# A depthwise convolution as sixteen 32x32 products on four PSUM banks, with q/k products two heads ahead and reordered first loads, in a bidirectional mLSTM block

## The edit

- The convolution uses 32x32 diagonal blocks: an item now covers the four blocks of a head (k and q) in 512 columns, with 5 taps x 16 products, into four banks. There are 4 instead of 8 convolution items a head, and 20 items instead of 24. Host-side weights and biases are rolled to match.
- ScalarE takes the four banks of an item as four lanes, in steps i, i, i+1 and i+2, and each is given back when it has been read.
- qkpre is split into qpre and kpre, so that q and k are held at the same time. Head 1 is done wholly in head 0's backward pass; of heads 2 and 3, 8 of the 16 Q items are done in the forward pass two heads before (every other step), the rest in the backward pass of the head before. The products of the pooling branch (u_unit) are spread over the forward pass of head 2 and both passes of head 3.
- At the start: 8 instead of 4 buffers for x, constants in two pieces, 14 of 20 items under the x loads, V products from step 3, wut and mixb loaded at step 8, wog later.

```diff
-    NI = 6 * NG
+    NI = 5 * NG
...
-    def q2(c0, g):
-        return [("Q", c0, g), ("Q", c0 + 1, g)]
-
-    def k_first(after_k):
-        o = q2(2, 0)
-        for g in range(1, NG):
-            o += q2(2, g) + [("C", 2, g - 1)]
-        o += after_k
-        return o
-
-    items = k_first(q2(0, 0) + [("C", 2, NG - 1)])
-    for g in range(1, NG):
-        items += q2(0, g)
-    items += [("C", 0, g) for g in range(NG)]
-    items0 = k_first([("C", 2, NG - 1)] + q2(0, 0))
-    for g in range(1, NG):
-        items0 += q2(0, g) + [("C", 0, g - 1)]
-    items0 += [("C", 0, NG - 1)]
-    item_at = [{u: k for k, u in enumerate(o)} for o in (items0, items)]
-    in_step = {i if i < NT else NT + 2 * (i - NT) + 1: i for i in range(NI)}
-    step_of = {k: i for i, k in in_step.items()}
-    UNDER = {5: 1, 6: 1, 9: 1, 10: 1, 11: 1, 13: 1, 14: 1, 15: 1}
+    def q4(g):
+        return [("Q", ci, g) for ci in (2, 3, 0, 1)]
+
+    def conv(g):
+        return [("C", 0, g)]
+
+    def needs(g):
+        return sorted({g, min(g + 1, NG - 1), max(g - 1, 0)})
+
+    order_x = q4(0) + q4(1) + conv(0) + q4(2) + conv(1) + q4(3) + conv(2) + conv(3)
+    order_o = [("Q", ci, g) for a in (0, 2) for c0 in (2, 0) for g in (a, a + 1) for ci in (c0, c0 + 1)] + [u for g in range(NG - 1, -1, -1) for u in conv(g)]
+    order_b = q4(3) + q4(2) + conv(3) + q4(1) + conv(2) + q4(0) + conv(1) + conv(0)
+    order_f = q4(3) + q4(2) + q4(1)[:2] + conv(3) + q4(1)[2:] + conv(2) + q4(0) + conv(1) + conv(0)
+    BACK_ALL = (0, 1, 2, 3, 3, 4, 4, 5, 6, 6, 7, 7, 8, 9, 9, 10, 10, 11, 12, 14)
+    BACK = (0, 1, 2, 3, 4, 6, 6, 7, 8, 9, 11, 14)
+    AHEAD = 2 * NG
+    U_AHEAD, U_BACK = 8, 14
+    U_FWD = (4, 5, 6, 7, 9, 10, 11, 12, 14, 15)
+    UNDER = {4: 1, 5: 1, 6: 1, 7: 1, 8: 1, 9: 1, 10: 1, 11: 1, 12: 2, 13: 1, 14: 1, 15: 2}
     K0 = sum(UNDER.values())
+    V0_AT = {t: [0, 1, 2] if t == 3 else [t - 1] for t in range(3, NT)}
+
+    def order_of(H):
+        return order_x if H == 0 else (order_o, order_b, order_f, order_f)[H % NH]
 
     def item_of(H, k):
-        return (items0 if H % NH == 0 else items)[k]
+        return order_of(H)[k]
 
     def n_item(H, u):
-        return H * NI + item_at[0 if H % NH == 0 else 1][u]
-
-    V_AT = {t: 3 + t // 2 for t in range(NT)}
-    U_AT = {3: 1, 4: 1, 5: 1, 6: 2, 7: 1, 8: 2, 9: 1, 10: 2, 11: 2, 12: 2, 13: 2, 14: 2, 15: 2, 16: 3}
-    G_AT = NT // 2 + 3
-
-    slot_of = {2: 0, 3: 1, 0: 0, 1: 1}
-    Q_LAST = item_at[1][("Q", 1, NG - 1)] + 1
-    K_LAST = item_at[1][("Q", 3, NG - 1)] + 1
-    W_AT = (0, step_of[Q_LAST - 1] - NT + 1)
+        return H * NI + order_of(H).index(u)
+
+    def last_q(H, half):
+        return max(n_item(H, u) for u in order_of(H) if u[0] == "Q" and u[1] // 2 == half) + 1
+
+    def back_items(P, i):
+        if P % NH == 0:
+            return [k for k in range(NI) if BACK_ALL[k] == i]
+        if P % NH < NH - 1:
+            return [AHEAD + j for j in range(NI - AHEAD) if BACK[j] == i]
+        return []
+
+    def ahead_items(P, t):
+        return [t // 2] if P % NH < NH - 2 and t % 2 == 1 else []
+
+    def u_step(P, s):
+        if P % NH == NH - 2:
+            return [(s - NT) // 2] if s >= NT and s % 2 == 1 else []
+        if P % NH == NH - 1:
+            if s < NT:
+                return [U_AHEAD + s] if s < U_BACK else []
+            return [U_AHEAD + U_BACK + U_FWD.index(s - NT)] if s - NT in U_FWD else []
+        return []
+
+    V_AT = {0: 3, 1: 3, 2: 4, 3: 4, 4: 5, 5: 5, 6: 5, 7: 6, 8: 6, 9: 7, 10: 7, 11: 7, 12: 8, 13: 8, 14: 9, 15: 9}
+    U_AT = {3: 1, 4: 1, 5: 1, 6: 2, 7: 1, 8: 1, 9: 1, 10: 2, 11: 2, 12: 2, 13: 2, 14: 1, 15: 2, 16: 1}
+    G_AT = 9
+    K_AT = {3: 0, 6: 1, 10: 2, 13: 3}
...
+        qpre = tile(es, "qpre", [2, S + 4], BF16)
...
-            qkpre = tile(st, "qkpre", [2, S + 4], BF16)
+            kpre = tile(st, "kpre", [2, S + 4], BF16)
...
-            diag = tile(st, "diag", [4, 5, 64], BF16)
+            diag = tile(st, "diag", [4, 5, 32], BF16)
...
-            xin = tile(st, "xin", [4, 1024])
+            xin0 = tile(st, "xin0", [4, 1024])
+        with contextlib.ExitStack() as st:
+            pad(st, "padb3", 16928)
+            xin4 = tile(st, "xin4", [4, 1024])
...
-        RINGS = {"under": (ps_u0, ps_u1), "first": (ps_u0, ps_u1, ps_b, ps_nc), "out": (ps_u0, ps_u1),
-                 "end": (ps_u0, ps_u1, ps_nb, ps_nc), "back": (ps_u0, ps_u1, ps_nb, ps_nc), "ahead": (ps_u0, ps_u1)}
+        RINGS = {"begin": (ps_u0, ps_u1, ps_na, ps_nb), "out": (ps_u0, ps_u1), "late": (ps_u0, ps_u1, ps_s, ps_p),
+                 "end": (ps_nb, ps_nc, ps_b, ps_na), "back": (ps_u0, ps_u1, ps_nb, ps_nc), "ahead": (ps_u0, ps_u1)}
         out_slots = [t for t in sorted(U_AT) for _ in range(U_AT[t])]
 
         def stage_of(H, k):
             if H == 0:
-                return "under" if k < K0 else "first"
+                return "begin"
             if H % NH == 0:
-                return "out" if out_slots[k] < NT else "end"
-            return "back" if step_of[k] < NT else "ahead"
+                return "end" if out_slots[k] == NT else "out" if item_of(H, k)[0] == "Q" else "late"
+            return "ahead" if H % NH > 1 and k < AHEAD else "back"
+
+        N_LANES = {"Q": 1, "C": 4}
+        under_slots = [t for t in sorted(UNDER) for _ in range(UNDER[t])]
+
+        def lane_places(H, k):
+            c = item_of(H, k)[0] == "C"
+            if H == 0 and k >= K0:
+                return [("first", 0, k)] * (4 if c else 1)
+            if H == 0:
+                t = under_slots[k]
+                late = ("x", 0, t + 1) if t + 1 < NT else ("first", 0, K0)
+                return [("x", 0, t)] * 2 + [late] * 2 if c else [("x", 0, t)]
+            if H % NH == 0:
+                t, sq = out_slots[k], H // NH - 1
+                late = ("o", sq, t if out_slots[min(k + 1, NI - 1)] == t else t + 1)
+                return [("o", sq, t)] * 2 + [late] * 2 if c else [("o", sq, t)]
+            if H % NH > 1 and k < AHEAD:
+                return [("f", H - 2, 2 * k + 1)]
+            i = BACK_ALL[k] if H % NH == 1 else BACK[k - AHEAD]
+            return [("b", H - 1, min(i + d, NT - 1)) for d in ((0, 0, 1, 2) if c else (0,))]
+
+        lane_lists = {}
+        for H in range(NSEQ * NH):
+            for k in range(NI):
+                for lane, at_ in enumerate(lane_places(H, k)):
+                    lane_lists.setdefault(at_, []).append((H, k, lane))
+        lane_order = [("x", 0, t) for t in range(NT)] + [("first", 0, k) for k in range(K0, NI)]
+        for sq in range(NSEQ):
+            for P in range(sq * NH, sq * NH + NH):
+                lane_order += [("b", P, i) for i in range(NT)] + [("f", P, t) for t in range(NT)]
+            lane_order += [("o", sq, t) for t in range(NT + 1)]
+        lane_out = {u: j + 1 for j, u in enumerate(u for at_ in lane_order for u in lane_lists.get(at_, []))}
+
+        def item_out(H, k):
+            return max(lane_out[(H, k, j)] for j in range(N_LANES[item_of(H, k)[0]]))
+
+        def unit_out(H, u):
+            return item_out(H, order_of(H).index(u))
+
+        def head_out(H):
+            return max(item_out(H, k) for k in range(NI))
 
         item_banks, item_free, used, at_ = [], [], {}, (None, 0)
         for H in range(NSEQ * NH):
@@ -317,15 +388,13 @@
                 if at_[0] != st_:
                     at_ = (st_, 0)
                 ring = RINGS[st_[1]]
-                mine = [(at_[1] + j) % len(ring) for j in range(1 if item_of(H, k)[0] == "Q" else 2)]
+                mine = [ring[(at_[1] + j) % len(ring)] for j in range(N_LANES[item_of(H, k)[0]])]
                 at_ = (st_, at_[1] + len(mine))
-                mine = [ring[j] for j in mine]
-                names = [id(b) for b in mine]
                 item_banks.append(mine)
-                item_free.append(max(used.get(m, 0) for m in names))
-                for m in names:
-                    used[m] = H * NI + k + 1
-        first_end = next(k for k in range(NI) if stage_of(NH, k) == "end") if NSEQ > 1 else NI
+                item_free.append(max(used.get(id(b), 0) for b in mine))
+                for j, b in enumerate(mine):
+                    used[id(b)] = lane_out[(H, k, j)]
+        first_late = order_o.index(("C", 0, NG - 1))
...
+        qk_pre = (qpre[:, 0], qpre[:, 1], kpre[:, 0], kpre[:, 1])
+        LANES = ((2, 0, 0), (3, 1, 1), (0, 2, 2), (1, 3, 3))
...
             def load_x(sq, t):
-                n = sq * NT + t
-                if n >= 4:
-                    e.wait_ge(v_xn, n - 3)
-                e.dma_start(out=xin[:, t % 4, :], in_=x_d[sq, t * 128:(t + 1) * 128, :]).then_inc(x_ld[t % 4], 16)
+                if t >= 8:
+                    e.wait_ge(v_xn, t - 7)
+                e.dma_start(out=xin_at(t), in_=x_d[sq, t * 128:(t + 1) * 128, :]).then_inc(x_ld[t % 8], 16)
...
-                    e.dma_start(out=cst[:, 0:512], in_=cst_d[:, 0:512]).then_inc(c_in[0], 16)
```

(266 more changed lines are left out.)

21 lines of the change are left out of this document (5 added, 16 removed).

## What the kernel has to compute

```python
h = rms_norm(x, norm_pre_g)
proj = jnp.einsum('bsd,de->bse', h, w_in)
u_a, z_a, q, k, v, o, z_b, gates, g_a, g_b = jnp.split(proj, split_points, axis=-1)
...                                         # pooling branch: windows 2/4/8/16, linear map, SiLU gate
qk = jax.nn.silu(centred_depthwise_conv(jnp.concatenate([q, k], axis=-1), conv_qk_w, conv_qk_b))   # 5 taps
q, k = jnp.split(qk, 2, axis=-1)
h_fwd = mlstm_direction(qh, kh, vh, i_pre[0], f_pre[0])        # 4 heads of 256, chunks of 128
h_bwd = flip(mlstm_direction(flip(qh), flip(kh), flip(vh), flip(i_pre[1]), flip(f_pre[1])))
hb = h_fwd + h_bwd
hb = hb * lax.rsqrt(jnp.mean(hb * hb, axis=-1, keepdims=True) + EPS)
y_b = hb * mlstm_norm_g * jax.nn.sigmoid(o) * jax.nn.silu(z_b)
merged = sigmoid(g_a + b_merge[0]) * (y_a @ w_proj_pool) + sigmoid(g_b + b_merge[1]) * (y_b @ w_proj_mlstm)
return x + rms_norm(merged @ w_out, norm_post_g)
```

## The kernel as it stood

| | |
|---|---|
| time, median of 3 runs | 1723.79 us (1722.25 to 1724.28) |
| the profiled execution's own time | 1726.96 us |
| its span, slowest core | 1724.3 us |
| granted TensorE clock of the cores | 0.986 to 0.994 |
| TensorE busy | 1630.8 us (95%) |
| VectorE busy | 801.4 us (46%) |
| ScalarE busy | 748.3 us (43%) |
| GpSimd busy | 370.6 us (21%) |
| TensorE's share of the chain that ended last | 91% |
| last load of x on that chain ends; first product of the first pass | 52.74 us; 99.83 us |
| eight products of 512 columns, start to next start | 1.73 us |
| one Silu of a convolution bank (L847) | 684 ns |
| TensorE's waits for the Silu into qkt, and of L562 for the casts into qkpre | 11.7 us, 6.5 us |
| convolution products (L562), of 64x64 | 1280 in all, 372 ns and more each in the records, overlapping |

### One profiled run, no edit

The page is one execution under the profiler, slowest core; times in us unless marked ns, Lnnn a source line. Parts: engine busy times, 40 slices in busy tenths (PEclk is TensorE's granted clock), DMA queues, the critical chain, the costliest instruction groups (busy, mean ns, idle before and its releaser), DMA issues.

```text
span 1724.3 us, 33884 instructions; the slowest of 8 cores (1713.6 to 1725.3 us)
## 1 busy us (share of the span) xinstructions
PE 1630.8 (95%) x10166; PEld 862.5 (50%) x10354; DVE 801.4 (46%) x2078; ACT 748.3 (43%) x1649; POOL 370.6 (21%) x589
## 2 busy tenths in 40 slices
PE   4889999999999999999988899999999999999998
PEld 3445555555555444444443455555565554444443
DVE  4336748475464322222434584664736542111246
ACT  4665555645443233333344555555554421111123
POOL 3202203031131123332111030221302211222221
PEclk9999999999999999999999999999999999999998
DMA  7932322224021534343963322241230160212247
GB/s 193 187 78 49 70 39 44 38 57 81 14 38 25 110 80 88 97 91 81 259 200 99 65 41 45 43 70 21 61 58 13 34 99 4 49 28 46 41 159 240
DMA packets 121006, 135.25 MB, mean 78 GB/s; under 512 B 91136, under 2 KB 99456, under 8 KB 116608
## 3 DMA queue, kind: packets, MB, share of 16 engines
q0 software_dynamic: 9504, 53.22, 17.7%
q1 hardware_dynamic: 111328, 79.86, 17.3%
HBM read 142.22 MB, written 23.07 MB: 96 GB/s over the span
## 4 chain that ended last, share of the span: by engine, by line
PE 91%; issue 3%; DMA 2%; ACT 2%; DVE 1%; DVEq 0%; POOL 0%; SPq 0%; ACTq 0%; POOLq 0%
PE ps_b L495 26%; PE ps_u L495 26%; PE ps_n L495 19%; PE ps_p L495 8%; PE ps_s L495 7%; PE ps_u L562 4%; DMA xT<-x_ch 1%; ACT qkt L847 1%; DMA xin<-x 1%; DMA cst<-consts 1%; PE ps_n L762 1%; PE ps_n L512 0%; ACT qkpre L882 0%; ACT L847 0%; DVE sp L1221 0%
## 5 line engine op out<-in xcount | busy, mean ns | idle before, releaser
L495 PE MATMUL ps_b<-wog,xT 128*128 128x512 bf16 x972 | 233.0, 379 | 3.2
L1196 DVE SCALAR_TENSOR_TENSOR cst<-cst,gx,ps_p 128x512 f32<-128x512 f32 x168 | 125.3, 746 | 169.8 <-PE ps_p L495 169.2
L1442 POOL TENSOR_SCALAR cbf<-cst,gx 128x512 bf16<-128x512 f32 x120 | 98.2, 818 | 279.9 <-DVE cst L1196 276.7
L1490 POOL TENSOR_TENSOR mgT<-tA,tB 128x512 bf16<-128x512 f32 x64 | 80.9, 1264 | 342.0 <-DVE tB L1323 342.0
L495 PEld LDWEIGHTS ps_b<-wog,xT 128*128 128x128 bf16 x1024 | 99.2, 98 | 95.8 <-issue 1.7
L495 PE MATMUL ps_u<-xT,wqk 128*128 128x512 bf16 x505 | 124.7, 387 | 13.5 <-ACT qkt L847 11.0
L847 ACT ACTIVATE tmp<-ps_n,rr 128x256 f32<-128x256 f32 x128 | 60.6, 473 | 146.4 <-DVE rr L1278 146.4
L495 PE MATMUL ps_n<-xT,wqk 128*128 128x512 bf16 x459 | 109.8, 379 | 1.5
L495 PE MATMUL ps_b<-wv,xT 128*128 128x256 bf16 x768 | 99.5, 273 | 0.0
L847 ACT ACTIVATE tgs<-ps_b 128x256 f32<-128x256 f32 x256 | 84.2, 381 | 29.2 <-PE ps_b L495 26.2
L847 ACT ACTIVATE qkt<-ps_u,par 128x512 bf16<-128x512 f32 x118 | 74.7, 684 | 39.0 <-PE ps_u L562 37.5
(11 more groups left out here) (264 smaller groups left out, 2995.4 us busy)
## 6 DMA issues: line engine op xcount, KB each, us to landing
xin<-x SPq DMA_DIRECT2D x32, 512.0 KB, 4.6
w<-w POOLq DMA_DIRECT2D x16, 1024.0 KB, 10.6
ybT<-x SPq DMA_DIRECT2D x32, 512.0 KB, 6.6
wog<-w_og POOLq DMA_DIRECT2D x8, 1024.0 KB, 10.4
y<-yo SPq DMA_DIRECT2D x16, 512.0 KB, 4.2
y<-ybT SPq DMA_DIRECT2D x15, 512.0 KB, 4.0
wv<-w_v POOLq DMA_DIRECT2D x8, 544.0 KB, 6.1
wqk<-w_k POOLq DMA_DIRECT2D x8, 512.0 KB, 7.0
```

Of the source, the lines that this page charges most:

```text
L495: ins = e.matmul(out, l, r, start=(i == 0), stop=(i == n - 1))
L1196: e.scalar_tensor_tensor(cst32[:, n % 2, :, :], cst32[:, (n - 1) % 2, :, :], gxs(GK, 0 if fwd else 1, H % NH, i), src, ALU.mult, ALU.add). ...
L1442: e.tensor_scalar(cbf[:, (t + 1) % 2, :, 0:256], cst32[:, m % 2, :, :], gxs(GS, 0, h, t + 1), 1.0, ALU.mult, ALU.mult).then_inc(g_cf, 1)
L1490: e.tensor_tensor(mgT[:, oc, g * 512:(g + 1) * 512], tA[:, k, :], tB[:, k, :], ALU.add).then_inc(g_mg, 1)
```

## Timing with the edit

Run time went up by 1.4%.

The changed kernel takes 1743.88 us (median; 1741.64 in its fastest run) against 1724.09 for the kernel before: 1.0144 of it, 95% interval 1.0107 to 1.0182. It is slower by about 20 us.

A forecast was written before the change was run, and what follows sets the result against it. The prediction took TensorE to bound the kernel wherever the change acts; 21 us from convolutions plus 15 at the start minus 2 for waits made 34 us saved, 1690 us, range 1664 to 1716.

The forecast's parts named there:

- the last term of the sum: Waits of TensorE on ScalarE: 5 us lost behind convolutions, some 3 us of waits falling away, 2 us lost net.
- TensorE bounds the kernel wherever the change acts: Whole kernel: TensorE is 95% busy and holds the chain for 91% of the span; only the start differs.
- A convolution item costs 2.4 us: Convolutions: 80 products at about 25 ns a pair plus 0.4 us; 0.65 us saved on each of 32, 21 us.
- A q/k product behind a convolution waits for one Silu: Directly behind a convolution holding all four banks: a 0.68 us Silu and handover, some 12 times; 5 us with back-to-back last convolutions.
- The waits to be saved from: TensorE's waits on Silu and casts: of 18 us, some 3 were to fall away.
- The start gives 15 us beyond the convolutions: Start: more q/k products under the x loads, 6 items instead of 16 behind the last x tile; 15 us saved.
- the transposes of k set the end: End of the start: the gates' chain and the transposes of k then set it; no separate size given.
- The strongest way to the other side: Convolutions: 50 ns a pair makes an item 4.4 us; 44 us lost, 13 gained at the start, 1755 us; slower 0.08.

## Looking back

### Why the prediction was wrong

The forecast was 1690 us, faster. The measured time is 1743.88, slower by 1.44%. The step that failed is the last term of the sum, 2 us net for all waits of TensorE on ScalarE, with nothing at all for the steps that lost their item. The cause of the measured time is the order of the work: **the convolutions gave about 49 us of TensorE time back, and new waits of TensorE on ScalarE, with the lower clock that came with them, took more than that.** Two causes were shown by runs. A convolution now holds all four banks of the ring, and in head 0's two backward passes q/k products and the next convolution want them at once: giving the twenty items of these passes other steps, with nothing else changed, took the time from 1743.9 to 1726.1 us. And the backward passes of heads 1 and 2 now have steps with no item in them, whose length is a round trip of V through ScalarE: 15 us of useless products put into twenty such steps did not lengthen the kernel (1722.3 us, against 1726.1 without, both with the items of head 1 moved as above). So nearly all of those 15 us is TensorE time that nothing uses.

An estimate by stage puts sizes to this, with 1.73 us for each q/k item and each item of the pooling branch, and 1.52 and 1.45 us for a convolution before and after. By that work core 0 should have taken about 51 us less, and it took 17 more: 68 us are lost. Some 30 stand in head 0's two backward passes, some 28 in the four backward passes of heads 1 and 2, which should each be 7.2 us shorter and are 0.1 us shorter, and about 10 in all other stages together.

Point by point:

- *TensorE bounds the kernel wherever the change acts.* Right for the kernel before: with 41 us of convolution products left out of it and its order kept, it took 1691.3 us, 33 less. It did not carry over to the changed kernel, and here the argument broke: it priced the change as if every pass stayed as full as it was, which left 2 us for the waits and nothing for the steps without an item. TensorE's idle time was 1.9 us in head 0's backward pass of the second sequence and became 12.8; in head 1's it went from 0.3 to 5.7.
- *A convolution item costs 2.4 us, since a pair of instructions costs 25 ns however little it streams.* Wrong, by 0.9 us to the cautious side. One tap of sixteen 32x32 products follows the other in 0.22 us, 13.5 ns a product, and an item took about 1.5 us. The 25 ns were read from two products on the whole array; products on different tiles did not keep that distance: in the timeline of one item, eight start at 220.65 us and the other eight of the tap at 220.68. The Trainium skill (TensorE: Matmul & The Clock Gate, sections "The mechanism" and "Measured speedup vs the span model") says that products on different tiles overlap and start a few ns apart, and reports 10.6 times for sixteen of them; the trace agrees in kind, with 0.03 us between those two groups of eight and a whole tap in the time of one full product. The Trainium skill also states, on the same page, a floor of about 25 ns from start to start for small products (section "Wait — 56ns, not 53.3ns?"); here, across tiles, 13.5 ns was measured. With 1.5 us an item the sum would have been 28 us more hopeful, further from the result: two errors of opposite sign.
- *A q/k product behind a convolution waits for one Silu, 5 us in all; 2 us lost net.* The mechanism was named, and its size was missed: 5 us were allowed for all of it, less than its own twelve waits of 0.68 us come to (8.2), and moving the items away from the held banks gave 18 us back. The waits to be saved from were also counted short: 11.7 us for Silus and 6.5 for casts are the longest row of each, and a second row of each holds 5.5 and 3.2 more. In all, waits for the Silus rose on core 0 from 17.8 us, in 12 waits, to 39.6 in 21. A product behind a convolution waits not for one Silu of 0.68 us but for the convolution to drain, for ScalarE to come to it, at times for a table load of 1.28 us, then the Silu (2.44 us in the example), and the products that want the third and fourth bank wait for the next steps of ScalarE's queue (1.80 us each). Head 0's two backward passes grew by 44 us where their added q/k items account for 14. Letting ScalarE read all four banks at once is no way out: it shortened the second of these passes from 55.6 to 48.9 us, left the first at 58.8, lengthened the backward passes of heads 1 and 2 from 43 to 44 us to 47 to 48.5, and the kernel took 1749.3 us.
- *Steps that have lost their item* were not in the sum at all. Before, each of the 16 steps of a backward pass had one. The changed kernel puts 12 items into the backward passes of heads 1 and 2 and leaves 5 of the 16 steps without any, and the passes did not get shorter by what was taken out: head 1's backward pass lost four q/k items (eight products, 1.73 us each) and went from 43.6 to 43.4 us. TensorE's waits for V's cast in the backward passes went from nothing to 18.7 us. Head 3's forward pass lost six items of the pooling branch, 1.73 us each and 10.4 in all, and fell by 7.3.
- *The start gives 15 us beyond the convolutions.* It gave 8.8 in all on core 0, of which the four convolution items fewer account for 6. The last x tile was transposed at 65.98 us instead of 60.38, behind 14 items instead of 8, which left six items for the 30 us up to the first backward pass. They could not fill them: the last two convolutions stand back to back on the same four banks, and the pass needs the transposed k of the last of them. TensorE's timeline there, core 0:

```profile
82.62 0.42 PE L636 MATMUL ps_u<-kpre,diag 32*32 32x512 bf16 x8
...
87.18 0.62 PE L636 MATMUL ps_u<-kpre,diag 32*32 32x512 bf16 x8 [3.65 <-ACT qkt L921]
...
87.56 0.67 PE L636 MATMUL ps_u<-kpre,diag 32*32 32x512 bf16 x8
...
87.98 0.67 PE L636 MATMUL ps_u<-kpre,diag 32*32 32x512 bf16 x8
...
88.41 0.67 PE L636 MATMUL ps_u<-kpre,diag 32*32 32x512 bf16 x8
...
92.27 1.01 PE L567 MATMUL ps_b<-ybT 128*128 128x256 bf16 x4 [2.73 <-ACT qkt L921]
```

  Silus of a whole convolution are waited for twice (3.65 and 2.73 us), and the chain then goes through a transposing DMA of 2.49 us. That the transposes of k set the end was forecast rightly; the time that the last convolutions need to get there was not counted.
- *The strongest way to the other side was that 80 small products cost 50 ns a pair.* It did not happen. The other side came by way of the term that had been put at 2 us, and of the steps without an item.

The clock. After the 3.65 us of idle time above, the taps start 0.38 to 0.43 us apart instead of 0.22: the granted clock there is 0.50 (87.18 to 90 us), which is 1.2 GHz, the lower of its two levels. In the profiled execution the first backward pass of head 0 took 69.0 us on core 6, at a granted clock of 0.77, 60.4 to 60.6 on the cores 1 to 5, at 0.94, and 58.8 on core 0, at 0.97, with the same instructions. So part of the loss is clock. It is not an independent cause as far as the runs show: with most of the bank waits moved away and the same instructions, the first of these passes went from 0.97 to 1.00 and the second from 0.90 to 0.96, and of the 19.6 us that the two gave back on core 0, 8.3 were busy time of the same products. No run changed the clock alone. The Trainium skill (TensorE: Matmul & The Clock Gate, section "A second HAM failure mode: psum-queue depth-cycling") tells of products that go round a set of banks and pause between groups so often that the clock swings and throughput falls; the trace agrees, with a granted clock of 1.00 in the second of these passes before and 0.90 after.

What stays open. How the loss splits between banks, empty steps and clock was not measured term by term, and the estimate above goes by stage only. No run put useful work back into the empty steps, and the kernel with the items moved off the banks is still 0.17% slower than the one before, so about 50 us of relieved TensorE time is not cashed in there. In its trace TensorE idles 123.5 us, against 90.6 before: 5.6 to 7.5 us in each backward pass of heads 0 to 2 (before 0.3 to 1.9), 1.7 in each of head 3 (before 0.3), while the start (30.3, before 33.7) and the output stage of the first sequence (16.0, before 14.6) are much as they were. Whether shorter Silus alone would free the banks in time was not measured. The new first loads were not run by themselves; only the trace speaks for them.

### What to carry to other kernels

When products become cheaper in a kernel that is 95% busy on TensorE, do not subtract their time: ask for each step what now stands between a product and the result it waits for, and how many banks are left for what comes next. A convolution that fills the whole ring of banks makes any product behind it that needs one of them wait for ScalarE, whatever TensorE could do; place the consumers of a bank a step after it is given back. A step stripped of its filler is as long as its round trip between engines, so work taken out of it earned next to nothing here; put something else in.

### What the runs showed of the hardware

- Sixteen 32x32 products of 512 columns on sixteen different tiles, four streams of different data into each quarter of the rows, take 0.22 us together, as one product on the whole array does (0.216 us); that is 13.5 ns a pair of LDWEIGHTS and MATMUL, below the 25 ns that two small products on the whole array take.
- Twenty added groups of four products of 448 columns, placed in idle time of TensorE, left the time as it was, to within 0.2% (1722.3 us, and 1726.1 without them).
- After 3.65 us without a product the granted clock was 0.50, and five taps of a convolution started 0.38 to 0.43 us apart, against 0.22 at a granted clock of 1.00.
